# A block with 32 experts on one core: the larger experts in rising instead of falling order

### Which function is being tuned?

```python
x = x + merged @ w_out[l]
h2 = rms_norm(x, norm2_g[l]).reshape(B * S, D)      # 512 x 1024
logits = (h @ router_w + router_b)                  # 512 x 32
top_v, top_i = lax.top_k(logits, TOP_K)             # 4 of 32
probs = jax.nn.softmax(top_v, axis=-1)
# for each expert e, the tokens that chose it:
gu = xb @ w_gate_up[e] + b_gate_up[e]               # 1024 x 2048
y = clamped_swiglu(gu) @ w_down[e] + b_down[e]      # 1024 x 1024
# out += probs * y
```

### Which lines change?

The rank of an expert is the number of experts with more tokens, with expert 0 put at rank 0. Before, rank r went to place min(2r, 63 - 2r). Now the place is looked up in a row of wanted ranks: place 0 wants rank 0, the odd places 1 to 31 want ranks 31 down to 16, as before, and the even places 2 to 30 want ranks 15 down to 1. The row is made by GpSimd, and two small VectorE operations in the chain that makes the order fall away.

```diff
+        wanted = region(8, 832, E)
...
+            link(nc.gpsimd.memset(wanted[:, 0:1], 0.0))
+            for first, n, rank in ((1, E // 2, E - 1), (2, E // 2 - 1, E // 2 - 1)):
+                link(nc.gpsimd.iota(wanted[:, first:first + 2 * n - 1:2], pattern=[[-1, n]], base=rank,
+                                    channel_multiplier=0, allow_small_or_imprecise_dtypes=True))
...
-            dve.wait_ge(pool_made, 19)
+            dve.wait_ge(pool_made, 22)
...
-            link(nc.vector.tensor_scalar(col_back, col_rank, -2.0, float(2 * E - 1), ALU.mult, ALU.add))
-            link(nc.vector.scalar_tensor_tensor(col_place, col_rank, 2.0, col_back, ALU.mult, ALU.min))
-            nc.vector.tensor_scalar(at_place, iota_e[0:E, :], col_place, None, ALU.is_equal).then_inc(places_ready, 1)
+            nc.vector.tensor_scalar(at_place, wanted[0:E, :], col_rank, None, ALU.is_equal).then_inc(places_ready, 1)
```

### What does the profiler show before the change?

One profiled execution on the slowest core, in us unless ns is written; L12 is line 12 of the kernel. 1 busy time (PEld: TensorE's weight loads), 2 busy tenths in 40 slices (PEclk: granted clock), 3 DMA queues, 4 the chain that ended last, 5 costly groups with the idle time before them and its releaser, 6 DMA issues.

```text
span 1515.5 us, 26332 instructions
## 1 busy us (share of the span) xinstructions
PE 1379.8 (91%) x8012; PEld 689.1 (45%) x8013; DVE 505.4 (33%) x1482; ACT 243.5 (16%) x408; POOL 129.0 (9%) x141
## 2 busy tenths in 40 slices
PE   6999999999489999999999899899989989887786
PEld 6997666679323433444443333333333333322222
DVE  5734443433523222222243232322322332223222
ACT  5422555221201000000010000100000000000000
POOL 1000001000011001000010101101011110100001
PEclk9999999999689999999999999999999999988888
DMA  9340032225467669999999999999999999999995
GB/s 308 100 129 29 14 98 87 81 87 222 181 245 291 257 253 399 379 393 351 413 353 415 411 414 403 409 417 409 415 411 411 407 410 415 410 410 413 416 415 187
DMA packets 94048, 464.91 MB, mean 307 GB/s; under 512 B 8488, under 2 KB 32968, under 8 KB 44856
## 3 DMA queue, kind: packets, MB, share of 16 engines
q1 hardware_dynamic: 81440, 434.14, 71.2%
q0 software_dynamic: 11696, 29.65, 7.4%
q10 hardware_dynamic: 872, 0.57, 0.1%
HBM read 449.23 MB, written 15.09 MB: 306 GB/s over the span
## 4 chain that ended last, share of the span: by engine, by line
DMA 42%; PE 26%; issue 2%; DVE 1%; SPq 1%; DVEq 0%; POOL 0%; ACT 0%; POOLq 0%; ACTq 0%
DMA ring<-in_w_gate_up_dram 22%; DMA ring<-in_w_down_dram 20%; PE PJ L1496 16%; PE SBK L1496 8%; PE TT L1549 1%; PE TT L1629 1%; DVE work L1141 0%; SPq L406 0%; SPq L353 0%; DVEq L353 0%; DVE work L1130 0%; SPq L403 0%; DVE work L1170 0%; DVE work L1172 0%; PE TT L1469 0%
## 5 line engine op out<-in xcount | busy, mean ns | idle before, releaser
L1496 PE MATMUL PJ<-ring,work 128*64 128x512 f32 (+2 forms) x3264 | 629.2, 538 | 73.1 <-DMA ring<-in_w_gate_up_dram 54.0
L1496 PEld LDWEIGHTS PJ<-ring,work 128*64 128x64 f32 (+2 forms) x3264 | 207.0, 134 | 423.7 <-issue 338.2
L1496 PE MATMUL SBK<-ring,work 128*64 128x512 f32 (+2 forms) x1632 | 297.3, 522 | 1.4 <-DVE work L1179 1.4
L1496 PEld LDWEIGHTS SBK<-ring,work 128*64 128x64 f32 (+2 forms) x1632 | 105.8, 132 | 188.9 <-issue 174.1
L1141 DVE COPY work<-PJ 128x256 f32<-128x256 f32 (+1 forms) x66 | 29.5, 489 | 288.3 <-PE PJ L1496 288.3
L524 POOL DMA_INDIRECT out_dram<-work,plan_i x42 | 66.2, 1577 | 616.5 <-issue 349.2
L735 ACT ACTIVATE work<-PJ 128x256 f32<-128x256 f32 (+1 forms) x66 | 25.4, 436 | 434.5 <-PE PJ L1496 434.5
L753 ACT ACTIVATE work<-SBK,plan_w 128x512 f32<-128x512 f32 (+2 forms) x42 | 27.7, 681 | 354.0 <-PE SBK L1496 354.0
L509 POOL DMA_INDIRECT work<-h_rows,plan_i x44 | 44.2, 1005 | 381.6 <-issue 208.6
L1284 PE MATMUL PJ<-w_hi,hT_hi 128*128 128x256 f32 x256 | 73.4, 287 | 0.0
L1284 PE MATMUL PJ<-w_lo,hT_hi 128*128 128x256 f32 x256 | 73.1, 286 | 0.0
(11 more groups left out here) (239 smaller groups left out, 1259.7 us busy)
## 6 DMA issues: line engine op xcount, KB each, us to landing
ring<-in_w_gate_up_dram SPq DMA_DIRECT2D x256, 1024.0 KB, 7.7
ring<-in_w_down_dram SPq DMA_DIRECT2D x128, 1024.0 KB, 7.4
raw<-in_w_in_dram SPq DMA_DIRECT2D x18, 1024.0 KB, 8.5
raw<-in_w_out_dram SPq DMA_DIRECT2D x4, 1024.0 KB, 6.6
work<-in_x_dram SPq DMA_DIRECT2D x4, 512.0 KB, 5.2
raw<-in_w_branch_b_dram SPq DMA_DIRECT2D x2, 1024.0 KB, 5.7
work<-rel_rows POOLq DMA_DIRECT2D x8, 256.0 KB, 4.1
raw<-in_w_branch_a_dram SPq DMA_DIRECT2D x2, 1024.0 KB, 5.5
```

The costliest lines, as they stand in the source:

```text
L1496: ins = mm(dst[j * b:(j + 1) * b, off + col:off + col + n], lhs[:, off + c * P + j_in * b:off + c * P + (j_in + 1) * b], w[:, j * W + col: ...
```

### How fast was the old version?

| | |
|---|---|
| median of 3 runs | 1517.22 us (1516.25 to 1518.57) |
| profiled execution, its own time | 1517.29 us |
| span of the trace | 1515.5 us |
| TensorE busy | 1379.8 us (91%) |
| product of gate and up weights (L1496, into PJ) | 3264 matmuls, 629.2 us busy |
| the same from 560 us on, by form | 64 rows: 1654; 32 rows: 1024; 128 rows: 192 (64 for an item) |
| the chain that ended last | DMA 42%, PE 26% |
| DMA, 560 to 800 us, in six windows of 40 us | 406, 384, 385, 355, 413, 358 GB/s; granted clock 1.00 |
| DMA, 800 to 1280 us | 411, 410, 412 GB/s; granted clock 0.99, 0.97, 0.99 |
| DMA, 1280 to 1440 us | 413 GB/s; granted clock 0.90 |
| DMA, 1440 us to the end | 301 GB/s; granted clock 0.85 |

### Faster or slower?

About level: a run takes 0.29% more time than it did.

The changed kernel takes 1521.43 us (median of 7 runs, 1519.77 to 1522.9) against 1517.39 us for the kernel before in the same comparison: a ratio of 1.0029, with a 95% interval of 1.0020 to 1.0039. It is slower by 0.3%. The profiled execution has a span of 1520.4 us against 1515.5.

What follows compares the result with a forecast made beforehand. Weight stream (32.1 us per expert) and TensorE alternate as limit. Place 24 at 1188.2, three 70.15 us pairs, 82.95 for the largest, 33.5 for the end: span 1515.1; forecast 1515.7 us, range 1510 to 1522.

Steps and rivals of the forecast that it cites:

- where the waiting goes and comes back: Expert stage: about 53 us of the stream's early waiting go and come back at the end as TensorE's surplus.
- the early waiting: Stream's waits behind early large experts: place 4's chunk 100 us later instead of 64, pairs behind some 17 more; about 53.
- the start of the stream: First chunk for place 2: issuable once item 0's down product ends at 473.31, landing at about 482 us.
- the sum: Expert stage to kernel end: place 24 at 1188.2, place 30 at 1398.7, largest done at 1481.6, span 1515.1 us.
- the three pairs: Places 24 to 29, each a large expert and the small one behind it: 70.15 us each, to 1398.7.
- the end behind it: Last expert and last scatter after the largest expert: as long as now, 33.5 us.
- the chances: Whole kernel: faster by over 0.2% 0.34, within 0.2% 0.46, slower by over 0.2% 0.20.
- that is nearly nothing: Whole kernel: span 1515.1 us, or up to 2 us less, against 1515.5 before, judged almost no change.
- The clock as named: Last stretch: TensorE's granted clock stays lower, each percent adding about 3 us, giving 1523; slower by over 0.2% had 0.20.
- the new instructions: Making the order: GpSimd's three instructions lie far ahead of their use; two VectorE links removed save a few tenths of a microsecond.

### Why the forecast held in its mechanism and missed the sign

**The main cause.** The kernel is 4 us slower, mostly because the largest expert now stands last but one, where less of its surplus falls into waits of TensorE for the stream. TensorE needs 43.9 us for a large item, 26.2 us for a small one and 23.9 us for the second item of the largest, and the stream brings an expert's weights every 32.1 us. In the place of a small expert the largest is 43.9 - 26.2 + 23.9 = 41.6 us more work. Over an undisturbed stream, one that never waits for TensorE, it costs 30.5 us at place 2 (of the places 0 to 31), 30.3 us at place 28, 33.9 us at place 30 and 44.4 us at place 31 (42.1 without a lowered clock at its first matmuls). So waits of TensorE take up about 11 us of the 41.6 in mid-stream, 7.7 at place 30 and none at place 31. A large expert without a second item, 17.7 us more work than a small one, gives the same: it costs 5.9 us in mid-stream and 10.2 us at place 30, so 11.8 and 7.5 us are taken up. The kernel before shows the one wait that is left for an item at place 30: TensorE stood idle for 7.13 us before the first chunk of the last expert, and its trace shows no wait for weights behind that.

With the rising order kept, all four large experts late, but a small one in place 30, the kernel took 1515.91 us, as before (1516.71 us in that comparison, ratio 0.9995, 0.9986 to 1.0004). With the falling order kept and only the largest expert moved to place 30 it took 1522.37 us (1.0038, 1.0025 to 1.0051). So the one place is enough.

**A smaller part: the clock, 1.6 of 5.0 us.** In the profiled executions the losses over an undisturbed stream add up to 48.2 us before and 53.2 after. The place of the largest expert brings 3.4 of these 5.0 us (30.5 to 33.9). The other 1.6 are a lowered clock at the first matmuls of the first large expert. The order does not force it: the kernel with the largest expert as the very last has the same order up to place 29, and there these 8 matmuls took 3.70 us instead of 5.40. With all four late and none last but one they took 3.70 us too, so some 1.7 of the 5.5 us between that kernel and the changed one are the clock.

**Right: where the waiting goes and comes back.** The forecast said that the early waits of the stream vanish and return at the end as TensorE's time. The trace has 403 to 416 GB/s from 500 us on where gaps were, and no transfer of weights on the chain from 1193.65 us to the end. In numbers, 48.2 us of loss became 53.2: the largest expert 30.5 to 33.9, the three others 17.7 to 19.3. The forecast had put the early waiting at about 53 us, too much by about 5.

**Wrong: the start of the stream, the largest miss of the sum.** The forecast put the first chunk of place 2 at 482 us, one transfer of 8.7 us after the last down product of the first item, and went on from there at 32.1 us for an expert to 1188.2 us for the first large expert of the new order (place 24). It was 1193.65, 5.4 us later. Of this, 3.2 us are the start itself: the transfer took 8.7 us as assumed, but it was issued at 476.5 us, 3.0 us behind the last chunk of place 1, and landed at 485.2. The same pause lies in the steady stream, where the last chunk of place 23 is issued at 1181.91 and the first of place 24 at 1184.81. The other 2.2 us came on the way to place 24, where the first turn of the ring took 34.95 us instead of 32.1. This miss alone is the whole distance between the forecast span of 1515.1 us and the measured 1520.4. It is also why the early waiting looked larger than it was: both terms were counted from the same start.

**Small errors that cancel.** The first of the three pairs took 71.8 us instead of 70.15, the others 70.06 and 70.07. The largest expert took 82.4 us against 82.95, and the end behind it 32.5 against 33.5. In sum these are 0.1 us, and that they cancel is luck.

**Wrong: the chances.** The step "that is nearly nothing" took two sums of about 50 us as equal that were known to some 5 us each, on a difference of which 3 us decide. The time of 1521.43 us lies within the range of 1510 to 1522, near its upper end, but faster had been called likelier than slower. Two prices of the same expert, set side by side, would have given the sign: at place 2 582.20 - 487.02 - 64.2 = 31.0 us, where 487.02 is its first matmul and 582.20 that of place 4, and at the end 82.95 + 33.5 - 81.0 = 35.5 us, where 81.0 is what the stream needs for that stretch (32.1 for one expert, 48.9 from the first chunk of the last expert to the end).

**The clock as named did not bring it.** The way to the slower side was a granted clock below full in the last stretch. It was 1.00 from 1200 to 1480 us in the changed kernel, and 0.90 from 1480 us to the end, where the kernel before had 0.81. A lowered clock did appear for the first matmuls of the first large expert, worth 1.7 us; the last section has the rows. It is not the whole: with the largest expert back at place 2 and another large one at place 30 the kernel took 1522.87 us, and that large expert, with the clock full, cost 10.2 us there against 5.9 us in mid-stream.

**Right: the new instructions cost nothing that shows.** With the falling order made in the new way the kernel took 1516.24 us, against 1516.71 us for the kernel before, a ratio of 0.9996 (0.9987 to 1.0005).

### What carries over to other kernels?

When a stream and an engine take turns as the limit, moving the heavy items along the stream does not make their surplus go away. Price one heavy item in mid-stream and at the end (its time to the end less what the stream needs for that stretch): here 5.9 against 10.2 us, and 30.3, 33.9 and 44.4 us at places 28, 30 and 31 of 0 to 31. The surplus is taken up only where the engine would otherwise wait for the stream; behind the last such wait, all of it is added to the time. Keep the heavy items away from the last two places, and count the start of a stream back from its steady part, not forward from one transfer.

### What did the runs show of the hardware?

The first matmuls of the first large expert ran slowly. For the changed kernel, the windows around them (engines' busy time, then granted clock, DMA share, GB/s):

```profile
1189.00:1193.60 4.60, 1.75 (x14) 1.38 (x12) 3.90 (x9) 1.08 (x3) 1.01 (x1) 1.00 1.06 383
1193.60:1196.00 2.40, 2.35 (x5) 1.12 (x6) 0.32 (x1) 0.00 (x0) 0.00 (x0) 0.80 0.99 416
1196.00:1199.10 3.10, 3.10 (x7) 1.31 (x6) 0.00 (x0) 0.00 (x0) 0.00 (x0) 0.60 1.04 436
```

TensorE was busy for 1.75 of 4.60 us, waiting for the first chunk, and then had a granted clock of 0.80 and 0.60, a mix of its levels of 1.2 and 2.4 GHz, though it was busy again; 8 matmuls took 5.40 us instead of 3.70. The large experts behind it, whose first chunk was there in time, had the full clock. With the large experts two places earlier the windows were these:

```profile
1123.70:1128.30 4.60, 3.64 (x22) 1.81 (x18) 2.15 (x4) 0.66 (x2) 0.33 (x1) 1.00 1.07 365
1128.30:1132.00 3.70, 3.66 (x10) 1.75 (x11) 1.93 (x6) 0.42 (x1) 0.68 (x1) 1.00 1.02 430
```

There TensorE had been busy for 3.64 of 4.60 us, and the clock stayed at 1.00. But a wait does not always bring the loss. The kernel with the largest expert as the very last has the same order up to place 29, and at place 24 it had nearly the same wait:

```profile
1189.10:1193.70 4.60, 1.54 (x14) 1.34 (x12) 4.12 (x9) 1.08 (x3) 1.01 (x1) 1.00 1.05 390
1193.70:1197.40 3.70, 3.63 (x9) 1.73 (x10) 0.10 (x1) 0.00 (x0) 0.00 (x0) 1.00 1.01 425
```

TensorE had been busy for 1.54 of 4.60 us, less than in the changed kernel, and the clock stayed at 1.00. The Trainium skill, on the page "TensorE: Matmul & The Clock Gate", in "What's actually happening", says that "the default state is throttled, and activity releases the throttle". The 0.60 behind the wait in the changed kernel fits this; what decides between two waits as alike as these no run here shows. Of the large experts that came behind a wait for their first chunk, four were slow: their first 8 matmuls took 5.23 us with the largest back at place 2, 5.33 with only the largest late, 5.40 in the changed kernel and 6.04 with the largest as the very last. Others took 3.70 us, as at 582.20 us in the kernel before.

The first turn of the ring, with one transfer of 10.27 us on the chain where the steady ones take 6.7 to 9.0, took 34.95 us instead of 32.1. What made it longer was not tried.

The largest expert at place 31 costs 10.5 us more than at place 30. Of these, 2.3 us are the clock; the other 8.2 us are near the 7.7 us that waits of TensorE take up at place 30 and nothing takes up at place 31. No run tried this part by itself.
